# Gate tiles of a feed-forward block's pairs 3 to 10 computed by seven half-size products

## The chip, the cores and the metric

The kernel runs on one core of one Trainium2 chip. The metric is the device time of one execution in microseconds (us). Before the change it is 1895.07 us, the median of three runs (1894.93 to 1895.79).

## The reference

The program computes two transformer blocks on 512 tokens with a model width of 1024. The change touches only the feed-forward part at the end of the second block:

```python
D_FF_2 = -(-8 * D_MODEL // (3 * 256)) * 256        # 2816 = 22 tiles of 128
h2 = rms_norm(x, ln2_g[l])
x = x + (jax.nn.silu(h2 @ w_ffn_gate[l]) * (h2 @ w_ffn_up[l])) @ w_ffn_down[l]
return rms_norm(x, lnf_g)
```

All matrix products are float32 products made of three products each: a factor is split into a high part and a low part (`_hi`, `_lo`), and high by high, low by high and high by low are summed.

## The kernel before, in words

Activations lie with the model dimension over the partitions: 8 tiles (`KT`) of 128 x 512 tokens. Weights come in **slabs** of 128 x 1024 values through four buffers (slots). SP loads a slab into `slab_raw` (L297), ACT rounds it into `slab_hi` (`split_hi`, L303), POOL subtracts it into `slab_lo` in four pieces of 256 columns (`split_lo`, L310), and PE multiplies it. ACT may round slab j+4 only when PE has used slab j, and SP may load over slab j when POOL has made its low part (and, where sums are made of a slab, when DVE has read it).

The feed-forward part goes over 11 **pairs** of hidden tiles (q = 0 to 10). The list `FFN_GROUPS` sets the order. A pair has a gate group (two slabs), an up group (two slabs), and from q = 2 to q = 9 also a down group (two slabs, four output tiles of the down projection of tiles that were made before). Then four "end" groups follow. Each engine walks the same list in program order (`ffn_pe`, `ffn_act`, `ffn_dve`, `ffn_pool`), and semaphores join them.

A **plain** group (gate before the change) is 2 tiles x 8 k x 3 = 48 matmuls over 512 columns into `bank_slab[0]` and `[1]` (L321 to L323). A **fast** group (up, q > 0, before the change) is the Strassen-Winograd form of the same 2 x 2 block product: seven products over half the tokens, each 4 k x 3 matmuls over 256 columns, 84 in all (`fast_products`, L859 to L861). It uses three other banks (f_1, f_2, f_3). It needs on top:

- sums of the four quarter blocks of the two weight slabs: DVE makes four (`w_sums_first` L821 and L824, `w_sums_second` L830 and L833), ACT rounds them in two halves (`w_sums_hi`, L840), DVE makes the low parts in two halves (`w_sums_lo`, L844). Products 2 and 3 read the first half, products 4 and 7 the second. There is one set of buffers, so a half may be rounded for the next fast group only when the products that read it (3, and 7) have ended.
- six steps on DVE ("posts") that put the half results together out of the banks (L1834 to L1850). Post 1 reads f_2 after product 2, and product 4 may be added to f_2 only after post 1. ACT copies product 1 aside first (`fast_p1_copy`, L851).

After the gate tile is scaled by `r_row` (into `relu0`, `relu1`), ACT makes its tanh (`relu_squared`, L1708) and DVE `silu` (L1778). The up tile is scaled into `relu_squared`, DVE multiplies (`product`, L1785), ACT rounds (`hidden`, L1714) and DVE makes the low part (`lo`, L1791). In the down group DVE adds each finished output tile to the residual (L1797); the two banks of this group alternate, so PE starts the third tile (x = 2) when DVE has added the first (x = 0).

## Time and profile before

| | |
|---|---|
| median of 3 runs | 1895.07 us |
| profiled execution, its own time | 1895.15 us |
| its span, first to last instruction | 1893.4 us |
| granted TensorE clock over the span | 0.999 |
| feed-forward part with pairs 3 to 9, one pair | 31.86 us (1700.92 to 1732.78) |

The profile gives for each engine how long it was busy, and for each group of instructions its mean time and what ended the idle time before it. A matmul's record is longer than the distance between two starts, since matmuls are pipelined: the length of a group is read from the first start of one group to the first start of the next.

### The profile page before, as it was taken

What the parts mean: (1) busy time and instruction counts of PE and PEld (TensorE: products, weight loads), DVE (VectorE), ACT (ScalarE), POOL (GpSimd) and SP (SyncE); (2) the same over time, 40 slices, a digit from 0 to 9 for tenths busy, and PEclk for the clock granted to TensorE, in tenths of its full rate; (3) what the DMA queues carried; (4) which work ended last, traced back from release to release, by engine and by line L of the source; (5) the groups of instructions that cost most, each with busy time, mean ns of one, the idle gap of its engine ahead of it and who ended that gap; (6) DMA issues with size and microseconds to landing.
All of it is one profiled execution on the core that took longest, in us unless ns stands there. A gap on an engine that the chain in (4) does not pass through costs nothing.

```text
span 1893.4 us, 31153 instructions
## 1 busy us (share of the span) xinstructions
PE 1884.2 (100%) x11449; PEld 1595.8 (84%) x11449; DVE 1172.5 (62%) x2020; ACT 762.1 (40%) x1499; POOL 1067.6 (56%) x1239
## 2 busy tenths in 40 slices
PE   9999999999999999999999999999999999999998
PEld 7788888888888888999898888888888889888887
DVE  7876777767642147677765558788622366565552
ACT  5334433444332245333433545545422443333333
POOL 5454335543445568677766844445564676564645
PEclk9999999999999999999999999999999999999999
DMA  4312221222223432323334322122243223232322
GB/s 161 99 46 89 78 77 31 80 89 69 66 89 100 133 101 89 112 90 101 102 110 138 123 90 78 58 75 68 78 152 104 85 89 105 100 101 93 108 89 89
DMA packets 53467, 176.74 MB, mean 93 GB/s; under 512 B 7744, under 2 KB 8576, under 8 KB 53120
## 3 DMA queue, kind: packets, MB, share of 16 engines
q1 hardware_dynamic: 52880, 172.85, 28.0%
q10 hardware_dynamic: 496, 2.65, 0.4%
q8 instruction: 59, 0.97, 0.2%
q14 instruction: 32, 0.26, 0.0%
HBM read 171.26 MB, written 4.23 MB: 93 GB/s over the span
## 4 chain that ended last, share of the span: by engine, by line
PE 98%; DVE 1%; POOL 0%; DMA 0%; issue 0%; ACT 0%; DVEq 0%
PE bank L321 19%; PE bank L323 19%; PE bank L322 19%; PE bank L909 5%; PE bank L910 5%; PE bank L911 5%; PE bank L861 4%; PE bank L860 4%; PE bank L859 4%; PE bank L2012 2%; PE bank L2006 2%; PE bank L2023 1%; PE bank L2263 1%; PE bank L2250 1%; PE bank L1276 1%; PE bank L1293 1%
## 5 line engine op out<-in xcount | busy, mean ns | idle before, releaser
L310 POOL TENSOR_TENSOR slab_lo<-slab_raw,slab_hi 128x256 fp32r<-128x256 f32 x1156 | 974.4, 877 | 774.1 <-ACT slab_hi L303 774.1
L321 PE MATMUL bank<-u_hi,slab_hi 128*128 128x512 f32 x1176 | 493.1, 419 | 0.2
L323 PE MATMUL bank<-u_hi,slab_lo 128*128 128x512 f32 x1176 | 460.6, 392 | 0.0
L322 PE MATMUL bank<-u_lo,slab_hi 128*128 128x512 f32 x1176 | 459.1, 390 | 0.0
L303 ACT CAST slab_hi<-slab_raw 128x1024 fp32r<-128x1024 f32 (+1 forms) x302 | 301.4, 1011 | 135.0 <-PE bank L911 50.7
L323 PEld LDWEIGHTS bank<-u_hi,slab_lo 128*128 128x128 f32 x1176 | 220.7, 188 | 48.3
L321 PEld LDWEIGHTS bank<-u_hi,slab_hi 128*128 128x128 f32 x1176 | 221.4, 188 | 44.6 <-issue 4.1
L322 PEld LDWEIGHTS bank<-u_lo,slab_hi 128*128 128x128 f32 x1176 | 221.8, 189 | 39.1 <-issue 1.9
L909 PE MATMUL bank<-part_hi,slab_hi 128*128 128x512 f32 x384 | 149.9, 390 | 0.1
L910 PE MATMUL bank<-part_lo,slab_hi 128*128 128x512 f32 x384 | 149.7, 390 | 0.0
L911 PE MATMUL bank<-part_hi,slab_lo 128*128 128x512 f32 x384 | 149.5, 389 | 0.0
L696 DVE SCALAR_TENSOR_TENSOR mtmp<-mtmp,bank 128x512 f32<-128x512 f32 x32 | 22.0, 688 | 133.2 <-PE bank L323 133.2
L909 PEld LDWEIGHTS bank<-part_hi,slab_hi 128*128 128x128 f32 x384 | 72.2, 188 | 15.6 <-DVE residual L1032 0.6
L911 PEld LDWEIGHTS bank<-part_hi,slab_lo 128*128 128x128 f32 x384 | 72.1, 188 | 15.3
L910 PEld LDWEIGHTS bank<-part_lo,slab_hi 128*128 128x128 f32 x384 | 72.2, 188 | 13.7
L840 ACT CAST w_sums_hi<-w_sums_raw 128x1024 fp32r<-128x1024 f32 x48 | 49.3, 1049 | 84.0 <-DVE w_sums_raw L830 84.0
L859 PE MATMUL bank<-x_sums_hi,w_sums_hi 128*128 128x256 f32 x288 | 81.5, 283 | 0.0
L860 PE MATMUL bank<-x_sums_lo,w_sums_hi 128*128 128x256 f32 x288 | 81.5, 283 | 0.0
L861 PE MATMUL bank<-x_sums_hi,w_sums_lo 128*128 128x256 f32 x288 | 81.5, 283 | 0.0
L1032 DVE TENSOR_TENSOR residual<-residual,bank 128x512 f32<-128x512 f32 x64 | 43.7, 682 | 53.5 <-PE bank L911 53.5
L844 DVE TENSOR_TENSOR w_sums_lo<-w_sums_raw,w_sums_hi 128x1024 fp32r<-128x1024 f32 x48 | 65.5, 1364 | 3.9 <-ACT w_sums_hi L840 3.9
L1797 DVE TENSOR_TENSOR residual<-residual,bank 128x512 f32<-128x512 f32 (+1 forms) x41 | 27.6, 673 | 61.1 <-PE bank L911 36.8
(438 smaller groups left out, 3750.3 us busy)
## 6 DMA issues: line engine op xcount, KB each, us to landing
slab_raw<-slabs SPq DMA_DIRECT2D x302, 512.0 KB, 3.6
g_and_cum_rows<-row_store SPq DMA_DIRECT2D x7, 512.0 KB, 6.2
residual<-x_t SPq DMA_DIRECT2D x4, 512.0 KB, 5.9
residual<-x_t SPq DMA_DIRECT2D x1, 2048.0 KB, 9.1
residual_store<-residual SPq DMA_DIRECT2D x1, 2048.0 KB, 8.8
residual<-residual_store ACTq DMA_DIRECT2D x1, 2048.0 KB, 9.3
out_t<-result_tok SPq DMA_DIRECT2D x4, 256.0 KB, 2.4
out_t<-residual SPq DMA_DIRECT2D x4, 256.0 KB, 2.6
```

What stands on the lines that cost most here:

```text
L303: act.copy(w_hi[s][:, k0:KT, :], raw[s][:, k0:KT, :]).then_inc(s_hi, 1)
L310: ins = pool.tensor_tensor(w_lo[s][:, ks, :], raw[s][:, ks, :], w_hi[s][:, ks, :].bitcast(F32), ALU.subtract)
L321: pe.matmul(bank, w_hi[s][:, k, :], x_hi[:, k, :], start=first, stop=False)
L322: pe.matmul(bank, w_hi[s][:, k, :], x_lo[:, k, :], start=False, stop=False)
L323: mm = pe.matmul(bank, w_lo[s][:, k, :], x_hi[:, k, :], start=False, stop=last)
L844: dve.tensor_tensor(ws_lo[:, 2 * h:2 * h + 2], ws_raw[:, 2 * h:2 * h + 2], ws_hi[:, 2 * h:2 * h + 2].bitcast(F32), ALU.subtract).then_inc( ...
L859: pe.matmul(bank[:, t1], wh, xh, start=start and k == 0, stop=False, skip_group_check=True)
L860: pe.matmul(bank[:, t1], wh, xl, start=False, stop=False, skip_group_check=True)
L861: mm = pe.matmul(bank[:, t1], wl, xh, start=False, stop=k == QT - 1, skip_group_check=True)
L909: pe.matmul(bank, w_hi[s][:, w, :], q_hi[p % 2][:, k, :], start=k == 0, stop=False)
L910: pe.matmul(bank, w_hi[s][:, w, :], q_lo[p % 2][:, k, :], start=False, stop=False)
L911: mm = pe.matmul(bank, w_lo[s][:, w, :], q_hi[p % 2][:, k, :], start=False, stop=k == QT - 1)
```

## The change

The gate groups of q = 3 to 10 become fast groups too. The names of what runs where:

- PE: 8 gate groups of 48 matmuls over 512 columns become 8 of 84 over 256 columns. In a pair two fast groups now stand back to back, and the banks `bank_slab` serve the down groups alone.
- DVE: for a gate group two scalings (L1774) go, and eight more instructions come for the posts, four for the weight sums, two for their low parts. The weight sums of the up slabs are made between the posts of the gate group, those of the next gate slabs between the posts of the up group. The low part of the up sums' second half is the first DVE instruction of the up group, ahead of both `silu`s and post 1. The low parts of the next gate sums stand in the down group, one ahead of the first residual addition.
- ACT: one copy and two casts more for a gate group, and the rounding of the down slabs moves from the up group to the end of the gate group.
- The order of the two gate tiles turns (`ffn_side`): tile 1 is ready first.
- POOL and SP: the same order of slabs. The second slab of a fast gate group is only needed in its second half (`fast_slab_start`), so ACT and POOL split half of it. SP now also waits, before it loads over gate slabs, for the sums made of them.

```diff
-FFN_FAST = [g for g, (kind, q, _) in enumerate(FFN_GROUPS) if kind == "up" and q > 0]
+FFN_FIRST = {"gate": 3, "up": 1}
+FFN_FAST = [g for g, (kind, q, _) in enumerate(FFN_GROUPS) if kind in FFN_FIRST and q >= FFN_FIRST[kind]]
...
+        def ffn_fast(kind, q):
+            return kind in FFN_FIRST and q >= FFN_FIRST[kind]
+        def ffn_side(kind, q, i):
+            return 1 - i if ffn_fast(kind, q) else i
...
-                        if x < 2:
+                        if x < 2 and not ffn_fast("gate", 2 * q + 2 + n // QT):
                             pe.wait_ge(*ffn_scaled("gate", 2 * q + 2 + n // QT, x))
+                        elif x < 2:
+                            pe.wait_ge(*(ffn_done(q, n + x - 2) if n else ffn_done(q - 1, KT - 2 + x)))
...
+                if kind == "gate" and ffn_fast(kind, q):
+                    f = fast_of[ph_ffn, g]
+                    hi(j + LEAD)
+                    fast_p1_copy(act, f)
+                    hi(j + LEAD + 1)
+                    w_sums_hi(act, f + 1, 0)
+                    hi(j + 2 * LEAD)
+                    hi(j + 2 * LEAD + 1)
+                    tanh(q, 0)
...
                 elif kind == "up":
+                    if ffn_fast("gate", q):
+                        w_sums_hi(act, fast_of[ph_ffn, g], 1)
                     tanh(q, 1)
...
+                if ffn_fast(kind, q):
+                    f = fast_of[ph_ffn, g]
+                    dst = rel if kind == "gate" else hsq
+                    before = f + 1 if kind == "gate" or q + 1 < FF2_PAIRS and ffn_fast("gate", q + 1) else None
+                    if kind == "up":
+                        if ffn_fast("gate", q):
+                            w_sums_lo(dve, f, 1)
+                            silu(q, 0)
+                        silu(q, 1)
+                    elif before:
+                        w_sums_first(dve, ph_ffn, j + 2, before)
+                    wait_again(dve, "fast_prod", 5 * f + 2)
+                    wait_again(dve, "fast_p1", f + 1)
+                    post(dve.tensor_tensor(f_v, f_p1, f_2[:, t1], ALU.subtract))
...
                 elif kind == "down":
-                    at_pair = 2 * q + 2 + n // QT
-                    lo(at_pair, 0)
+                    pair = 2 * q + 2 + n // QT
+                    lo(pair, 0)
+                    if ffn_fast("gate", pair + 1):
+                        w_sums_lo(dve, fast_of[ph_ffn, g + 1], 0)
                     down(g, q, n, 0)
-                    lo(at_pair, 1)
+                    lo(pair, 1)
+                    down(g, q, n, 1)
+                    if ffn_fast("gate", pair + 1):
+                        w_sums_lo(dve, fast_of[ph_ffn, g + 1], 1)
```

In the changed kernel the line numbers shift: L840 is L841, L844 is L845, L303 is L304, L1708 (tanh) is L1718, L1778 (`silu`) is L1806, L1785 is L1813, L1791 (`lo`) is L1819, L1797 (residual) is L1825, and the posts L1834 to L1850 are L1849 to L1877.

**DVE, the end of a gate group and the start of its up group.** Before (`relu_168` and `relu_169` are the two gate tiles, `mtmp_71` holds product 1, L1834 is post 1 of the up group):

```order
L1774 TENSOR_TENSOR relu_168<-bank,r_row 128x512 [waits ffn_lo,slab_used]
L844 TENSOR_TENSOR w_sums_lo<-w_sums_raw,w_sums_hi 128x1024 [waits edif_then_fast_u_hi]
L1778 SCALAR_TENSOR_TENSOR relu_168<-relu_squared_170,relu_168 128x512 [waits ffn_tanh]
L1774 TENSOR_TENSOR relu_169<-bank,r_row 128x512 [waits ffn_lo,slab_used]
L1778 SCALAR_TENSOR_TENSOR relu_169<-relu_squared_171,relu_169 128x512 [waits ffn_tanh]
L1834 TENSOR_TENSOR mtmp_71<-mtmp_71,bank 128x256 [waits fk_then_fast_p1,kk_ps_then_fast_prod]
```

The same place in the changed kernel (L1869 is post 5 of the gate group, L1849 post 1 of the up group):

```order
L1869 TENSOR_TENSOR relu_169<-bank,mtmp_71 128x256 [waits slab_used]
L1871 TENSOR_TENSOR relu_169<-relu_169,r_row 128x512 [waits decay_b_then_fast_post]
L1875 TENSOR_TENSOR relu_168<-mtmp_71,bank 128x256 [waits kk_ps_then_fast_prod]
L1877 TENSOR_TENSOR relu_168<-relu_168,r_row 128x256 [waits decay_b_then_fast_post]
L845 TENSOR_TENSOR w_sums_lo<-w_sums_raw,w_sums_hi 128x1024 [waits edif_then_fast_u_hi]
L1806 SCALAR_TENSOR_TENSOR relu_169<-relu_squared_171,relu_169 128x512 [waits ffn_tanh]
L1806 SCALAR_TENSOR_TENSOR relu_168<-relu_squared_170,relu_168 128x512 [waits ffn_tanh]
L1849 TENSOR_TENSOR mtmp_71<-mtmp_71,bank 128x256 [waits fk_then_fast_p1,kk_ps_then_fast_prod]
```

Between the two gate tiles' scaling and post 1 stood one `silu`; now a low part of the sums and two `silu`s stand there.

**ACT, gate and up group of a pair.** Before (`slab_hi_53` to `_56` are the four slots, L1708 the tanh):

```order
L303 CAST slab_hi_54<-slab_raw_50 128x512 [waits slab_landed1,slab_used]
L840 CAST w_sums_hi<-w_sums_raw 128x1024 [waits kk_ps_then_fast_prod,fvt_then_fast_sum] x2
L1708 ACTIVATE relu_squared_170<-relu_168 128x512 [waits ffn_scaled]
L1708 ACTIVATE relu_squared_171<-relu_169 128x512 [waits ffn_scaled]
L851 COPY mtmp_71<-bank 128x256 [waits decay_b_then_fast_post,kk_ps_then_fast_prod]
L303 CAST slab_hi_55<-slab_raw_51 128x1024 [waits slab_landed2,slab_used]
L303 CAST slab_hi_56<-slab_raw_52 128x1024 [waits slab_landed3,slab_used]
```

In the changed kernel (from the copy of the gate group's product 1 to the first slab cast of the down group):

```order
L852 COPY mtmp_71<-bank 128x256 [waits decay_b_then_fast_post,kk_ps_then_fast_prod]
L304 CAST slab_hi_56<-slab_raw_52 128x512 [waits slab_landed3,slab_used]
L841 CAST w_sums_hi<-w_sums_raw 128x1024 [waits kk_ps_then_fast_prod,fvt_then_fast_sum]
L304 CAST slab_hi_53<-slab_raw_49 128x1024 [waits slab_landed0,slab_used]
L304 CAST slab_hi_54<-slab_raw_50 128x1024 [waits slab_landed1,slab_used]
L1718 ACTIVATE relu_squared_171<-relu_169 128x512 [waits ffn_scaled]
L841 CAST w_sums_hi<-w_sums_raw 128x1024 [waits kk_ps_then_fast_prod,fvt_then_fast_sum]
L1718 ACTIVATE relu_squared_170<-relu_168 128x512 [waits ffn_scaled]
L852 COPY mtmp_71<-bank 128x256 [waits decay_b_then_fast_post,kk_ps_then_fast_prod]
L841 CAST w_sums_hi<-w_sums_raw 128x1024 [waits kk_ps_then_fast_prod,fvt_then_fast_sum] x2
L304 CAST slab_hi_55<-slab_raw_51 128x1024 [waits slab_landed2,slab_used]
L1724 ACTIVATE part_hi_172<-relu_169 128x512 [waits ffn_act]
```

Both halves of the up sums were rounded in one go in the gate group. Now the second half is rounded after the first tanh, and the down slabs are rounded before that tanh. The last cast of the "x2" row is the next gate sums' second half, and it stands ahead of the slab cast and of `hidden` in the down group.

**DVE, the down group.** Before:

```order
L1791 SCALAR_TENSOR_TENSOR part_lo_175<-relu_169,part_hi_173 128x512 [waits ffn_hi]
L1797 TENSOR_TENSOR residual<-residual,bank 128x512 [waits qk_ps_then_down_half]
L1791 SCALAR_TENSOR_TENSOR part_lo_175<-relu_168,part_hi_173 128x512 [waits ffn_hi]
L1797 TENSOR_TENSOR residual<-residual,bank 128x512 [waits slab_used]
L1797 TENSOR_TENSOR residual<-residual,bank 128x512 [waits qk_ps_then_down_half]
```

In the changed kernel:

```order
L1819 SCALAR_TENSOR_TENSOR part_lo_175<-relu_169,part_hi_173 128x512 [waits ffn_hi]
L845 TENSOR_TENSOR w_sums_lo<-w_sums_raw,w_sums_hi 128x1024 [waits edif_then_fast_u_hi]
L1825 TENSOR_TENSOR residual<-residual,bank 128x512 [waits qk_ps_then_down_half]
L1819 SCALAR_TENSOR_TENSOR part_lo_175<-relu_168,part_hi_173 128x512 [waits ffn_hi]
L1825 TENSOR_TENSOR residual<-residual,bank 128x512 [waits slab_used]
L845 TENSOR_TENSOR w_sums_lo<-w_sums_raw,w_sums_hi 128x1024 [waits edif_then_fast_u_hi]
L1825 TENSOR_TENSOR residual<-residual,bank 128x512 [waits qk_ps_then_down_half]
```

A low part of the next gate sums now stands ahead of the first residual addition, and another ahead of the third.

## Rows read from the trace of the kernel before

**Rows 1.** The page, part 1: busy us, share of the span, instructions.
```profile
PE 1884.2 (100%) x11449; PEld 1595.8 (84%) x11449; DVE 1172.5 (62%) x2020; ACT 762.1 (40%) x1499; POOL 1067.6 (56%) x1239
```

**Rows 2.** The page, part 4: the chain that ended last, by engine.
```profile
PE 98%; DVE 1%; POOL 0%; DMA 0%; issue 0%; ACT 0%; DVEq 0%
```

**Rows 3.** Timeline of PE: gate, up, down (first, third tile), next gate.
```profile
1700.92 0.39 PE L321 MATMUL bank<-u_hi,slab_hi 128*128 128x512 f32 x1
...
1711.80 0.28 PE L859 MATMUL bank<-u_hi,slab_hi 128*128 128x256 f32 x1
...
1721.75 0.28 PE L861 MATMUL bank<-u_hi,w_sums_lo 128*128 128x256 f32 x1
1721.87 0.40 PE L909 MATMUL bank<-part_hi,slab_hi 128*128 128x512 f32 x1
...
1727.34 0.39 PE L909 MATMUL bank<-part_hi,slab_hi 128*128 128x512 f32 x1
...
1732.78 0.39 PE L321 MATMUL bank<-u_hi,slab_hi 128*128 128x512 f32 x1
```

**Rows 4.** Instructions of L859: duration ns min/median/max, first and last start.
```profile
L859 PEld LDWEIGHTS bank<-x_sums_hi,w_sums_hi x288: 192/192/192, 741.9 to 1844.5; 128*128 128x128 f32 x144
```

**Rows 5.** Timeline of DVE, end of an up group and start of down.
```profile
1720.63 0.42 DVE L1843 TENSOR_TENSOR relu_squared<-bank,mtmp 128x256 f32<-128x256 f32 x1 [1.02 <-PE bank L861]
1721.09 1.30 DVE L1845 TENSOR_TENSOR relu_squared<-relu_squared,r_row 128x512 f32<-128x512 f32 x1
1722.42 1.12 DVE L1785 TENSOR_TENSOR relu<-relu,relu_squared 128x512 f32<-128x512 f32 x1
1723.46 0.41 DVE L1848 TENSOR_TENSOR relu_squared<-mtmp,bank 128x256 f32<-128x256 f32 x1
1723.90 0.52 DVE L1850 TENSOR_TENSOR relu_squared<-relu_squared,r_row 128x256 f32<-128x256 f32 x1
1724.45 0.69 DVE L1785 TENSOR_TENSOR relu<-relu,relu_squared 128x512 f32<-128x512 f32 x1
1725.06 0.69 DVE L1791 SCALAR_TENSOR_TENSOR part_lo<-relu,part_hi 128x512 fp32r<-128x512 f32 x1
1725.66 0.68 DVE L1797 TENSOR_TENSOR residual<-residual,bank 128x512 f32<-128x512 f32 x1
```

**Rows 6.** Timeline of ACT, the same pair.
```profile
1704.73 2.01 ACT L840 CAST w_sums_hi<-w_sums_raw 128x1024 fp32r<-128x1024 f32 x2 [2.99 <-DVE w_sums_raw L830]
...
1712.72 0.63 ACT L1708 ACTIVATE relu_squared<-relu 128x512 f32<-128x512 f32 x1 [4.41 <-DVE relu L1774]
...
1719.19 1.05 ACT L303 CAST slab_hi<-slab_raw 128x1024 fp32r<-128x1024 f32 x1 [3.50 <-PE bank L861]
1723.57 0.63 ACT L1714 ACTIVATE part_hi<-relu 128x512 fp32r<-128x512 f32 x1 [3.33 <-DVE relu L1785]
```

**Rows 7.** Timeline of POOL, the same pair, and all its slab pieces.
```profile
1714.82 9.32 POOL L310 TENSOR_TENSOR slab_lo<-slab_raw,slab_hi 128x256 fp32r<-128x256 f32 x12 [10.68 <-ACT slab_hi L303]
1725.22 6.49 POOL L310 TENSOR_TENSOR slab_lo<-slab_raw,slab_hi 128x256 fp32r<-128x256 f32 x8 [1.08 <-ACT slab_hi L303]
```

**Rows 8.** All slab pieces of POOL, as in rows 4.
```profile
L310 POOL TENSOR_TENSOR slab_lo<-slab_raw,slab_hi x1156: 717/741/1773, 13.6 to 1872.9; 128x256 fp32r<-128x256 f32 x193
```

**Rows 9.** Timeline of DVE, gate group: sums and low parts.
```profile
1701.72 0.69 DVE L821 TENSOR_TENSOR w_sums_raw<-slab_raw 128x512 f32<-128x512 f32 x1
1702.33 1.23 DVE L824 TENSOR_TENSOR w_sums_raw<-slab_raw,slab_raw 128x512 f32<-128x512 f32 x1
1707.56 1.22 DVE L844 TENSOR_TENSOR w_sums_lo<-w_sums_raw,w_sums_hi 128x1024 fp32r<-128x1024 f32 x1
```

**Rows 10.** Instructions of L844, as in rows 4.
```profile
L844 DVE TENSOR_TENSOR w_sums_lo<-w_sums_raw,w_sums_hi x48: 1207/1218/1761, 733.4 to 1835.0; 128x1024 fp32r<-128x1024 f32 x48
```

**Rows 11.** Instructions of L1791, as in rows 4.
```profile
L1791 DVE SCALAR_TENSOR_TENSOR part_lo<-relu,part_hi x22: 679/684/1226, 1554.5 to 1852.2; 128x512 fp32r<-128x512 f32 x22
```

**Rows 12.** Windows: busy us (instructions) by engine, granted clock, DMA share, GB/s.
```profile
1700.00:1862.00 162.00, 162.00 (x913) 142.73 (x912) 90.89 (x130) 54.23 (x68) 89.34 (x111) 1.00 0.30 98
```

More of the change, by code:

```diff
@@ L1721, in ffn_act @@
                 j = 2 * g
-                if kind == "gate":
+                if kind == "gate" and ffn_fast(kind, q):
[7 more added lines that the diff above has]
+                    tanh(q, 0)
+                elif kind == "gate":
                     hi(j + LEAD)
@@ L1821, in ffn_dve @@
                     gate(g, q, 1)
-                elif kind == "up" and q == 0:
+                elif kind == "up":
                     silu(q, 1)
```

104 lines of the change are left out of this document (58 added, 46 removed).

## Prediction

> **What bounds the kernel now.** I read the page's busy times first: PE is busy for 100% of the span, DVE for 62%, POOL for 56%, ACT for 40% [rows 1]. The chain that ended last lies on PE for 98% [rows 2], and in the stretch of the change PE has no idle time at all at a granted clock of 1.00, which is the level of 2.4 GHz [rows 12]. So fewer PE microseconds count in full, and so does every wait that PE gets. The question is what slack DVE, ACT and POOL have in one pair, which the timelines answer.
>
> **What PE saves.** A plain gate group lasts from 1700.92 to 1711.80, 10.88 us, so 0.227 us for each of 48 matmuls. A fast up group lasts from 1711.80 to 1721.87, 10.07 us, so 0.120 us for each of 84 [rows 3]. A gate group that becomes fast therefore saves 0.81 us, and eight of them 6.5 us. Seven eighths of the columns cost 93% of the time, not 87.5%, because a half-size matmul costs more than half: this is all that there is to gain. The Trainium skill ("TensorE: Matmul & The Clock Gate", section "Back-to-back issue gap") gives columns / 2.4 GHz + 2.5 ns for a warm gap, so 215.8 and 109.2 ns. By it the saving would be 48 x 215.8 less 84 x 109.2 ns, an estimate of 1.19 us a pair and 9.5 us in all. The rows have 227 and 120 ns, and they decide.
>
> **What a contended DVE instruction costs.** A DVE instruction of 128x512 takes 0.69 us, but with both inputs in SBUF it takes 1.12 to 1.30 us while POOL makes slab pieces [rows 5, 9]; scalar_tensor_tensor is struck too (L1791: 0.68 in the median, 1.23 at most) [rows 11]. The 1024-wide `w_sums_lo` takes 1.22, at most 1.76 us [rows 10]: the surcharge is the same 0.54, not twice the time, so DVE waits for one POOL piece (0.74 us) and then runs at full speed. POOL pieces in turn reach 1.77 us [rows 8]. Instructions that read a bank are not struck (0.41 to 0.42 us at 256 columns in the same stretch) [rows 5]. The Trainium skill says the same and it speaks against this change ("SBUF — State Buffer", section "Who interferes with whom"): a DVE instruction with two SBUF inputs contends with a GpSimd instruction that reads SBUF, and the loser blocks for all of it. With a whole piece of 0.74 us in place of 0.54 for each link below, the sum would be about 6 us higher; the trace has 0.54.
>
> **First new wait: product 4 of the up group.** I count from the first matmul of the up group. Products start every 12 x 0.12 = 1.44 us, so product 4 is due at 4.32. It needs post 1, which DVE reaches only after the low part of the sums' second half and both `silu`s. A matmul's record ends 0.28 us after its start [rows 3], and the waiter starts some 0.04 us later.
> - Product 6 of the gate group ends at -1.28. Post 5 runs from -1.24, the scaling from -0.78; it takes 1.30 with POOL at work and ends at 0.52 (the up group of before shows exactly this in L1843 and L1845, before 1721.87 [rows 5]).
> - ACT: first tanh 0.55 to 1.18, then the rounding of the second half, 1.05 us with a start some 0.09 before the end of the one ahead, to 2.14 [rows 6].
> - DVE has done post 6 and the short scaling by 1.4. `w_sums_lo` runs 2.18 to 3.94 (1.76), the `silu`s to 5.08 and 6.22 (1.23 each), post 1 from 6.13 to 6.55.
> - PE then needs the release and a weight load of 0.19 [rows 4]: product 4 starts at 6.78, **2.46 us late**.
>
> With POOL idle the same chain is: scaling to -0.09, tanh to 0.57, rounding to 1.53, `w_sums_lo` 1.57 to 2.79, `silu`s to 3.39 and 3.99, post 1 to 4.32, PE at 4.55, **0.23 us late**. The end that counts is where POOL is. ACT rounds the first down slab when product 5 of the gate group ends, at -2.72 (before it starts at once there, 1719.19 [rows 6]), to -1.64. From -1.6 POOL has two whole slabs, eight pieces at about 0.70 us free [rows 7, 8], so to +4.0 at least, and each DVE instruction that it lets pass pushes it further, beyond the last `silu`. So all four links meet POOL, and I take 2.46. Eight times: **19.7 us**.
>
> **Second new wait: third tile of the down group.** Counted from the first matmul of the down group, it is due at 5.47 (1727.34 less 1721.87 [rows 3]). Before, the first residual addition runs 3.79 to 4.47 [rows 5]: 0.8 us of slack after the 0.23 for release and load. Now ACT rounds the gate sums' second half first, which waits for product 7 of the up group: 0.20 to 1.25, the slab to 2.21, `hidden` to 2.75. DVE: `lo` 2.79 to 3.48 free (4.02 contended), `w_sums_lo` to 4.61 (5.69), the addition to 5.21 (6.29), PE at 5.44 (6.52). **0 to 1.05 us late.** POOL starts on the slab at 2.25, so it is at work, but with how much of a piece left is luck; I take two thirds, 0.7. The first of the eight down groups still has the old order in its up group, where POOL runs twelve pieces into the down group [rows 7] and the last `product` ends only at 3.27 (1725.14 less 1721.87 [rows 5]), so each step is some 0.4 to 0.6 later; 1.3 there. Together 7 x 0.7 + 1.3 = **6.2 us**.
>
> **What costs nothing.** In the gate group DVE has the first residual work and two weight sums (0.69 to 1.23 each [rows 9]) before post 1 is ready at 3.1, and the other two sums before product 4 ends at 5.9; PE needs post 1 at 4.32, so about 1 us is spare. In the up group the sums stand behind post 1 and find time after it. ACT's surplus, one copy of 256 columns and two casts of 1.05 us a pair, is far from 31.86 us. The gate's second slab is split by half, which frees two POOL pieces. Loads run slabs ahead: gate slabs are loaded over the last up slabs from mid gate group, a whole up group ahead of their sums. The low part that stands ahead of the third residual addition ends before that tile does. If one of these covers were gone it would cost its overrun, tenths of a microsecond in each of eight pairs.
>
> **Sum.** -6.5 + 19.7 + 6.2 = +19.4 us. The profiled execution took 1895.15 us for a span of 1893.4; it becomes 1914.6, and since the median of the runs is 0.08 us lower, 1914.5 us. A pair grows from 31.86 to 31.86 - 0.81 + 2.46 + 0.7 = 34.2 us.
>
> **Bounds.** With all links free: -6.5 + 8 x 0.23 = -4.6, so 1890.5. With all contended: -6.5 + 19.7 + 8 x 1.05 + 0.6 = +22.2, so 1917.3.
>
> **The rivals.**
> - *Both waits as walked*, +14 to +23: chance 0.74. For it: the rows on the surcharge and POOL's place.
> - *Partly contended*: POOL and DVE fall into step so that `silu` starts just ahead of a piece (the median of L1791 is the free 0.68 although POOL is often at work beside it [rows 11]). Each free link gives back 0.54, for eight pairs 4.3 us. With two or three free and a smaller second wait: +3 to +14, say 1904. Chance 0.13.
> - *Faster*: POOL is not at work in the start of the up group, because the two slab casts come later than I think or its pieces end early. Then the walk gives 1890.5. It decides at a sum of new waits below 0.81 us a pair, so with product 4 late by under 0.6; three of the four surcharges would have to be absent. Against it: the cast is released by product 5, as in the row of before. Chance 0.08.
> - *A further wait or a lower clock*: repeated gaps of 2.5 us might take TensorE to its level of 1.2 GHz. The stretch of before has no such gap and clock 1.00 throughout [rows 12], so no row shows it. One group of 10 us at half clock a pair would give 80 us more; even a tenth of that, or a POOL run that grows until a down slab's low part is late, gives 1922 or more. Chance 0.05.
>
> **Numbers.** The likeliest case alone is 1909 to 1918. The range for eight in ten reaches into the partly contended case: 1904 to 1918.5. A change of 0.2%, 3.8 us, is about what a measurement tells from none. Faster by more than that: 0.07. Within: 0.04. Slower: 0.89.
>
> **What would show it.** In the changed profile: fast gate groups of 10.07 us between starts; PE idle once in each up group before product 4, some 2.4 us, released by DVE's post 1; `w_sums_lo` at the start of the up group at 1.76 and the `silu`s at 1.2 us; PE idle some 0.7 us before the third tile of the down group, released by a residual addition; a pair of 34.2 us; clock still 1.00. The forecast is wrong if `w_sums_lo` starts well before 2.2 us into the up group, if the `silu`s there take 0.69 us, or if POOL has no slab then.

## The result, and the profile after

The changed kernel takes 1917.14 us in the median of four runs (1915.48 to 1919.48). The kernel before takes 1895.22 us in four runs beside it. The ratio is 1.0116, with an interval of 1.0099 to 1.0134: slower, by 21.9 us. The forecast was 1914.5 us, in a range of 1904.0 to 1918.5. The profiled execution took 1915.48 us for a span of 1913.7 us.

The page of the changed kernel, part 1 (busy us, share of the span, instructions) and part 4 (the chain that ended last, by engine):

```profile
PE 1884.0 (98%) x11737; PEld 1605.3 (84%) x11737; DVE 1238.9 (65%) x2116; ACT 775.4 (41%) x1523; POOL 1082.1 (57%) x1223
...
PE 92%; DVE 5%; ACT 1%; issue 1%; POOL 0%; DMA 0%; DVEq 0%; ACTq 0%
```

Beside [rows 1] and [rows 2]: the chain lay on PE for 98%, now for 92%, and DVE has 5%. Part of the chain has moved from PE to work that was hidden before. PE's waits show how long it waits for that work (us in total, times, longest one):

```profile
PE bank L860 <- DVE mtmp L1849: 15.9, 8, 2.0
PE bank L910 <- DVE residual L1825: 4.6, 8, 2.3
PE bank L2111 <- DVE inv_t_full L2500: 1.7, 1, 1.7
```

The first two rows are the two new waits: product 4 waits for post 1 (L1849) once in each of eight pairs, and the third tile of the down group waits for a residual addition (L1825) in each of eight down groups. The third row is at the very start of the program, and the kernel before has the same wait there (1.7 us). The timeline of PE over one pair (start us, us of one; in brackets the idle time ahead of it and what ended it):

```profile
1711.68 0.28 PE L860 MATMUL bank<-u_hi,slab_hi 128*128 128x256 f32 x1
...
1721.76 0.28 PE L860 MATMUL bank<-u_hi,slab_hi 128*128 128x256 f32 x1
...
1725.96 0.28 PE L862 MATMUL bank<-x_sums_hi,w_sums_lo 128*128 128x256 f32 x1
1728.22 0.36 PE L860 MATMUL bank<-x_sums_hi,w_sums_hi 128*128 128x256 f32 x1 [1.99 <-DVE mtmp L1849]
...
1734.05 0.40 PE L910 MATMUL bank<-part_hi,slab_hi 128*128 128x512 f32 x1
...
1740.00 0.50 PE L910 MATMUL bank<-part_hi,slab_hi 128*128 128x512 f32 x1 [0.33 <-DVE residual L1825]
...
1745.58 0.28 PE L860 MATMUL bank<-u_hi,slab_hi 128*128 128x256 f32 x1
```

Read by the distances between starts, as [rows 3] were: the gate group now lasts 10.08 us (10.88 before), the up group 12.29 (10.07), the down group 11.53 (10.91). The pair has grown from 31.86 to 33.90 us. Product 4 was due 0.12 us after 1725.96 and came at 1728.22, 2.14 us late. The bracket says 1.99, less than that, because the record of the matmul ahead lasts longer than the distance to the next start.

Two more places make up the difference. The first of the eight down groups takes 15.16 us (1594.88 to 1610.04), where it took 10.91 before. It has the longest wait, 2.5 us between starts beyond the usual distance, and then something that the trace of before does not show at all (timeline of PE):

```profile
1600.12 0.39 PE L912 MATMUL bank<-part_hi,slab_lo 128*128 128x512 f32 x1
1602.85 0.50 PE L910 MATMUL bank<-part_hi,slab_hi 128*128 128x512 f32 x1 [2.35 <-DVE residual L1825]
...
1604.87 0.63 PE L911 MATMUL bank<-part_lo,slab_hi 128*128 128x512 f32 x1
1605.29 0.63 PE L912 MATMUL bank<-part_hi,slab_lo 128*128 128x512 f32 x1
```

The windows of the same stretch (busy us by engine with instructions, then the granted clock, DMA share, GB/s; the first row ends ahead of it):

```profile
1598.00:1603.00 5.00, 2.65 (x13) 1.88 (x12) 4.96 (x6) 1.85 (x3) 5.00 (x5) 1.00 0.37 118
1603.50:1607.50 4.00, 4.00 (x13) 3.08 (x12) 1.90 (x3) 0.00 (x0) 4.00 (x5) 0.59 0.47 161
```

PE is busy all the time from 1603.50, yet its starts are 0.42 us apart in the rows above instead of 0.227, and the granted clock is 0.59: for some 3 us TensorE is at its level of 1.2 GHz. It costs 1.5 us: that is what a pair with such a stretch takes more than a pair without one in e3 and e8 below. The text calls it a slow stretch from here on. How often it happens is counted at the end of the experiments.

The account of the profiled span, 1893.4 to 1913.7 us, so +20.3:

| term | forecast | measured |
|---|---|---|
| gate groups, 8 x 0.80 | -6.5 | -6.4 |
| up groups, 8 x 2.22 | +19.7 | +17.8 |
| down groups, 7 x 0.62 | +4.9 | +4.3 |
| the first down group, 15.16 less 10.91, without the slow clock | +1.3 | +2.75 |
| slow clock after it | 0 | +1.5 |
| the part begins later (1594.43 to 1594.88) | 0 | +0.45 |
| sum | +19.4 | +20.4 |

The median is 1.7 us above this execution: the other three took 1916.51, 1917.77 and 1919.48 us at clocks of 0.997, 0.997 and 0.996, where the profiled one has 0.999. They have no profile. The experiments show what a clock of 0.996 is made of in an execution that has one.

### The profile page after: what moved, and what is told of

It reads as the page before. It is cut to its first block, busy times and chain, and to the rows that moved or that the text cites. A ratio compares the mean times of both kernels' runs of the same rounds, so it can differ in the third digit from the quotient of the medians.

```text
span 1913.7 us, 31897 instructions
## 1 busy us (share of the span) xinstructions
PE 1884.0 (98%) x11737; PEld 1605.3 (84%) x11737; DVE 1238.9 (65%) x2116; ACT 775.4 (41%) x1523; POOL 1082.1 (57%) x1223
## 4 chain that ended last, share of the span: by engine, by line
PE 92%; DVE 5%; ACT 1%; issue 1%; POOL 0%; DMA 0%; DVEq 0%; ACTq 0%
PE bank L322 17%; PE bank L324 17%; PE bank L323 17%; PE bank L860 5%; PE bank L862 5%; PE bank L861 5%; PE bank L910 4%; PE bank L911 4%; PE bank L912 4%; PE bank L2065 2%; PE bank L2059 2%; DVE w_sums_lo L845 1%; PE bank L2076 1%; PE bank L2316 1%; DVE relu L1806 1%
## 5 line engine op out<-in xcount | busy, mean ns | idle before, releaser
L322 PE MATMUL bank<-u_hi,slab_hi 128*128 128x512 f32 x1048 | 443.4, 423 | 0.2
L324 PE MATMUL bank<-u_hi,slab_lo 128*128 128x512 f32 x1048 | 410.8, 392 | 0.0
L323 PE MATMUL bank<-u_lo,slab_hi 128*128 128x512 f32 x1048 | 409.2, 390 | 0.0
L304 ACT CAST slab_hi<-slab_raw 128x1024 fp32r<-128x1024 f32 (+1 forms) x302 | 298.7, 999 | 89.7 <-PE bank L324 49.2
L324 PEld LDWEIGHTS bank<-u_hi,slab_lo 128*128 128x128 f32 x1048 | 196.7, 188 | 43.4
L322 PEld LDWEIGHTS bank<-u_hi,slab_hi 128*128 128x128 f32 x1048 | 197.3, 188 | 39.6 <-issue 4.1
L860 PE MATMUL bank<-x_sums_hi,w_sums_hi 128*128 128x256 f32 x384 | 109.2, 284 | 15.9 <-DVE mtmp L1849 15.9
L841 ACT CAST w_sums_hi<-w_sums_raw 128x1024 fp32r<-128x1024 f32 x64 | 66.9, 1049 | 142.0 <-DVE w_sums_raw L831 128.1
L861 PE MATMUL bank<-x_sums_lo,w_sums_hi 128*128 128x256 f32 x384 | 108.6, 283 | 0.0
L862 PE MATMUL bank<-x_sums_hi,w_sums_lo 128*128 128x256 f32 x384 | 108.6, 283 | 0.0
L845 DVE TENSOR_TENSOR w_sums_lo<-w_sums_raw,w_sums_hi 128x1024 fp32r<-128x1024 f32 x64 | 92.5, 1445 | 6.8 <-ACT w_sums_hi L841 6.8
L860 PEld LDWEIGHTS bank<-x_sums_hi,w_sums_hi 128*128 128x128 f32 x384 | 73.6, 192 | 17.3 <-issue 17.3
```

The source lines that it names most:

```text
L304: act.copy(w_hi[s][:, k0:KT, :], raw[s][:, k0:KT, :]).then_inc(s_hi, 1)
L322: pe.matmul(bank, w_hi[s][:, k, :], x_hi[:, k, :], start=first, stop=False)
L323: pe.matmul(bank, w_hi[s][:, k, :], x_lo[:, k, :], start=False, stop=False)
L324: mm = pe.matmul(bank, w_lo[s][:, k, :], x_hi[:, k, :], start=False, stop=last)
L845: dve.tensor_tensor(ws_lo[:, 2 * h:2 * h + 2], ws_raw[:, 2 * h:2 * h + 2], ws_hi[:, 2 * h:2 * h + 2].bitcast(F32), ALU.subtract).then_inc( ...
L860: pe.matmul(bank[:, t1], wh, xh, start=start and k == 0, stop=False, skip_group_check=True)
```

## The experiments

**The theories.** Theory A is that of the forecast: the waits come from the chain of `w_sums_lo`, two `silu`s and post 1, and its length comes from the order of the instructions and from POOL, whose slab pieces stretch each DVE instruction with two inputs in SBUF. It says that either remedy helps, less POOL work in that place or another order. Against it stands the view that POOL has no part in it and the order alone counts, or that DVE has too little room for the added work, so that a wait taken away in one place returns in another (Rival B in the expectations, each time with what it would give). Theory C is about the rest: an idle gap of some 2 us can be followed by a slow stretch of TensorE, a cost by itself beyond the gap. Its rival, D, is that times differ between executions for some other reason.

The rows of the changed kernel by which A is read. DVE, from the end of a gate group on (the up group starts at 1721.76):

```profile
1720.98 1.22 DVE L1871 TENSOR_TENSOR relu<-relu,r_row 128x512 f32<-128x512 f32 x1
...
1723.83 1.64 DVE L845 TENSOR_TENSOR w_sums_lo<-w_sums_raw,w_sums_hi 128x1024 fp32r<-128x1024 f32 x1 [0.76 <-ACT w_sums_hi L841]
1725.39 2.35 DVE L1806 SCALAR_TENSOR_TENSOR relu<-relu_squared,relu 128x512 f32<-128x512 f32 x2
1727.67 0.41 DVE L1849 TENSOR_TENSOR mtmp<-mtmp,bank 128x256 f32<-128x256 f32 x1
...
1736.87 0.80 DVE L1819 SCALAR_TENSOR_TENSOR part_lo<-relu,part_hi 128x512 fp32r<-128x512 f32 x1 [0.66 <-ACT part_hi L1724]
1737.59 1.76 DVE L845 TENSOR_TENSOR w_sums_lo<-w_sums_raw,w_sums_hi 128x1024 fp32r<-128x1024 f32 x1
1739.27 0.68 DVE L1825 TENSOR_TENSOR residual<-residual,bank 128x512 f32<-128x512 f32 x1
```

ACT and POOL at the same place:

```profile
1719.08 1.05 ACT L304 CAST slab_hi<-slab_raw 128x1024 fp32r<-128x1024 f32 x1 [1.72 <-PE bank L862]
...
1722.77 1.03 ACT L841 CAST w_sums_hi<-w_sums_raw 128x1024 fp32r<-128x1024 f32 x1
...
1720.20 8.13 POOL L311 TENSOR_TENSOR slab_lo<-slab_raw,slab_hi 128x256 fp32r<-128x256 f32 x8 [4.48 <-ACT slab_hi L304]
```

POOL's eight pieces run from 1720.20 to 1728.33. That covers the chain from the scaling to the end of post 1 at 1728.08.

### e1: less POOL work in that place

For the down slabs of the pairs with a fast gate POOL makes only the last of four low pieces; the other three are left out. The last pair's down slabs belong to an end group, which the edit doesn't touch.

```diff
-                    split_lo(pool, ph_ffn, 0, j + LEAD, fast_slab_start(ph_ffn, j + LEAD))
+                    g = (j + LEAD) // 2
+                    light = FFN_GROUPS[g][0] == "down" and ffn_fast("gate", FFN_GROUPS[g - 1][1])
+                    split_lo(pool, ph_ffn, 0, j + LEAD, 3 * QT // 2 if light else fast_slab_start(ph_ffn, j + LEAD))
```

> The changed kernel, but POOL makes only the last of the four low pieces of each down slab of pairs 3 to 9 (three quarters of those low parts are left out of the result). All else, the order on DVE and ACT too, is as it was. Theory A (DVE's instructions with two SBUF inputs wait for POOL's pieces): the wait before product 4 of the up group falls from 2.15 to about 0.3 us, w_sums_lo (L845) at the start of the up group takes 1.22 us and the silus 0.69; the wait of the third down tile stays at about 0.5, since the pieces at work there are those of the gate slabs. Total about 1902 us. Rival B (the order of DVE and ACT alone makes product 4 late, the durations matter little): the wait stays above 1.5 us and the total at 1912 or more.

Measured: 1902.30 us in one run, so 14.8 us less than the changed kernel's median. The waits of PE:

```profile
PE bank L910 <- DVE residual L1825: 4.6, 8, 2.3
PE bank L860 <- DVE mtmp L1849: 2.0, 1, 2.0
```

The timeline of DVE with the same chain (its up group starts at 1715.18), and under it that of POOL:

```profile
1714.39 0.69 DVE L1871 TENSOR_TENSOR relu<-relu,r_row 128x512 f32<-128x512 f32 x1
...
1716.72 1.22 DVE L845 TENSOR_TENSOR w_sums_lo<-w_sums_raw,w_sums_hi 128x1024 fp32r<-128x1024 f32 x1 [0.47 <-ACT w_sums_hi L841]
1717.87 1.28 DVE L1806 SCALAR_TENSOR_TENSOR relu<-relu_squared,relu 128x512 f32<-128x512 f32 x2
1719.07 0.41 DVE L1849 TENSOR_TENSOR mtmp<-mtmp,bank 128x256 f32<-128x256 f32 x1
...
1713.62 0.74 POOL L311 TENSOR_TENSOR slab_lo<-slab_raw,slab_hi 128x256 fp32r<-128x256 f32 x1 [4.48 <-ACT slab_hi L304]
1715.06 0.75 POOL L311 TENSOR_TENSOR slab_lo<-slab_raw,slab_hi 128x256 fp32r<-128x256 f32 x1 [0.70 <-ACT slab_hi L304]
```

No instruction of PE, ACT or DVE was changed, and yet the scaling takes 0.69 instead of 1.22 us, `w_sums_lo` 1.22 instead of 1.64, the two `silu`s 1.28 instead of 2.35. In seven pairs product 4 is only 0.13 us late, too little to be listed as a wait. The wait stays in the last, the one pair that kept its POOL work. A pair lasts 31.87 us. The wait in the down group stays as it was, since the slabs made beside it are not the ones lightened. So POOL makes some 2 us of the chain, which is 0.53 + 0.42 + 1.07 us in the three rows: Theory A holds for the first wait, and the view that POOL has no part in it does not.

### e2: another order, with POOL as it is

Both `silu`s go behind post 1. Only DVE's order changes.

```diff
                         if ffn_fast("gate", q):
                             w_sums_lo(dve, f, 1)
-                            silu(q, 0)
-                        silu(q, 1)
                     elif before:
...
                     post(dve.tensor_tensor(f_v, f_p1, f_2[:, t1], ALU.subtract))
+                    if kind == "up":
+                        if ffn_fast("gate", q):
+                            silu(q, 0)
+                        silu(q, 1)
```

> Only the two silus of an up group move behind its post 1. Theory A (product 4 waits for post 1, which waits in DVE's queue behind both silus): the wait at product 4 goes, but post 2 now stands behind the silus and the next sums, so a wait of about 1.4 us comes before product 6; the wait in the down group stays at 0.5 to 0.75. Total about 1907 us. Rival B (product 4 is late because the low part of the sums comes late, not because of the silus): product 4 stays late by 1 us or more and nothing appears at product 6; total about 1915 us.

Measured: 1902.95 us in one run. PE's waits:

```profile
PE bank L860 <- DVE mtmp L1857: 5.5, 7, 0.8
PE bank L910 <- DVE residual L1825: 4.0, 8, 1.7
```

The row of PE's timeline where product 6 starts:

```profile
1724.30 0.39 PE L860 MATMUL bank<-x_sums_hi,slab_hi 128*128 128x256 f32 x1 [0.78 <-DVE mtmp L1857]
```

The wait for post 1 is gone. Post 2 is now late instead: product 6 waits for the second post (L1857), 0.94 us between starts beyond the usual distance, because the two `silu`s and two weight sums (L822, L825) stand ahead of it. 1.4 us were expected there. The total is 4 us below what was expected, for three reasons: this wait is shorter; the last pair, which makes no sums for a next gate, has none (its up group lasts 10.08 us); and the first down group lasts 12.90 us where it was 15.16, with a wait 0.6 us shorter and no slow stretch behind it. The pair is 32.72 us, where it was 33.90. The wait moved and shrank: this order alone is worth 1.2 us a pair. That the sums have to go further back too is what e4 tries.

### e3: the down group alone

The low part of the next gate sums' first half goes behind the first residual addition.

```diff
                     lo(pair, 0)
+                    down(g, q, n, 0)
                     if ffn_fast("gate", pair + 1):
                         w_sums_lo(dve, fast_of[ph_ffn, g + 1], 0)
-                    down(g, q, n, 0)
                     lo(pair, 1)
```

> Only in the down group: the low part of the next gate sums' first half moves behind the first residual addition. Theory A (that low part makes the addition late): the wait before the third tile falls from 0.48 to 0 in seven down groups and from 2.5 to about 0.5 in the first, a wait of up to 0.2 may come at the fourth tile; the wait at product 4 stays at 2.15. With the long gap of 2.5 us gone, the stretch of slow matmuls behind it (starts 0.43 us apart, TensorE's level of 1.2 GHz) goes too. Total about 1909 us. Rival B (the addition is late because of ACT, which casts the sums and the slab ahead of hidden): the wait stays above 0.3 in the seven; total 1914 or more.

Measured: 1914.26 us in one run, 5 us above what was expected. PE's waits:

```profile
PE bank L860 <- DVE mtmp L1849: 15.9, 8, 2.0
PE bank L910 <- DVE residual L1825: 0.7, 1, 0.7
```

PE's timeline, the starts of three gate groups in a row:

```profile
1743.26 0.28 PE L860 MATMUL bank<-u_hi,slab_hi 128*128 128x256 f32 x1
...
1778.03 0.28 PE L860 MATMUL bank<-u_hi,slab_hi 128*128 128x256 f32 x1
...
1811.30 0.28 PE L860 MATMUL bank<-u_hi,slab_hi 128*128 128x256 f32 x1
```

As for the wait the expectation was right: it is gone in seven down groups, and 0.8 us are left in the first. But the two pairs shown are 34.77 and 33.27 us long, with the same waits. Five of the pairs are long, and in each of them the starts after product 4's are 0.21 us apart for some 3 us instead of 0.12. These are slow stretches of TensorE at the 2 us gap, each worth 1.5 us. There are five, and the expectation had counted on none: 7.5 us more. Against that the part begins 1.15 us earlier than in the profile of the changed kernel (1593.73 for 1594.88), and each of the seven down groups is shorter by 0.62 us (10.91) and not only by the 0.48 of its wait. Together that leaves the 5 us that were missed. So a gap costs more than its length, at times.

### e4: all moves together

On ACT the first tanh goes behind the rounding of the second half of the sums. On DVE the `silu`s go behind post 1 as in e2, the next gate slabs' sums all behind post 3, and their low parts behind the second and the third residual addition.

```diff
                     hi(j + 2 * LEAD)
                     hi(j + 2 * LEAD + 1)
-                    tanh(q, 0)
...
                     if ffn_fast("gate", q):
                         w_sums_hi(act, fast_of[ph_ffn, g], 1)
+                        tanh(q, 0)
                     tanh(q, 1)
...
-                    elif before:
-                        w_sums_first(dve, ph_ffn, j + 4, before)
...
                     elif before:
+                        w_sums_first(dve, ph_ffn, j + 4, before)
                         w_sums_second(dve, ph_ffn, j + 4, before)
...
                     lo(pair, 0)
-                    if ffn_fast("gate", pair + 1):
-                        w_sums_lo(dve, fast_of[ph_ffn, g + 1], 0)
                     down(g, q, n, 0)
                     lo(pair, 1)
                     down(g, q, n, 1)
                     if ffn_fast("gate", pair + 1):
-                        w_sums_lo(dve, fast_of[ph_ffn, g + 1], 1)
+                        w_sums_lo(dve, fast_of[ph_ffn, g + 1], 0)
                     down(g, q, n, 2)
+                    if ffn_fast("gate", pair + 1):
+                        w_sums_lo(dve, fast_of[ph_ffn, g + 1], 1)
                     down(g, q, n, 3)
```

> Four moves together, no work changed: on ACT the first tanh behind the rounding of the up sums' second half; on DVE the silus behind post 1, the next gate sums behind post 3, and their low parts behind the second and third residual addition. By theory A each chain then ends ahead of PE: no wait at products 4 or 6 and none in seven of the down groups; the first down group may wait up to 2.4 us, since POOL still runs its old order there. 1895.2 - 6.5 + 2.4 = 1891 us, faster than both kernels. Rival B (DVE is simply overloaded in a pair of two fast groups, and a wait moved comes back elsewhere): PE idle of 1 us or more a pair at another place, total 1900 or more.

Measured: a median of 1889.90 us in ten runs (1889.61 to 1891.11) beside 1894.84 us for the kernel before. The ratio is 0.9974 (0.9964 to 0.9983): faster by 4.9 us. The only wait of PE in this part:

```profile
PE bank L910 <- DVE residual L1825: 1.3, 1, 1.3
```

The window over the part (columns as above):

```profile
1600.00:1870.00 270.00, 268.78 (x1817) 250.15 (x1818) 218.16 (x308) 104.07 (x140) 182.45 (x186) 1.00 0.29 98
```

PE's timeline, the starts of two gate groups in a row:

```profile
1668.92 0.28 PE L860 MATMUL bank<-u_hi,slab_hi 128*128 128x256 f32 x1
...
1699.98 0.28 PE L860 MATMUL bank<-u_hi,slab_hi 128*128 128x256 f32 x1
```

A pair is 31.06 us, 0.80 below before, which is the saving of the gate group and nothing else. POOL and DVE do the same work as in the changed kernel, and the `silu`s still take 1.87 us together beside POOL instead of 1.28. So the work fits; it was only in the wrong order, and Rival B's overloaded DVE is ruled out. Which of the moves could be left out was not run.

### e5: the down slabs rounded later

The other way to take POOL out of the start of the up group: ACT's two casts of the down slabs go back into the up group, where they stood before the change.

```diff
                     w_sums_hi(act, f + 1, 0)
-                    hi(j + 2 * LEAD)
-                    hi(j + 2 * LEAD + 1)
                     tanh(q, 0)
...
-                    if not ffn_fast("gate", q):
-                        hi(j + LEAD)
-                        hi(j + LEAD + 1)
+                    hi(j + LEAD)
+                    hi(j + LEAD + 1)
```

> The changed kernel with one part of it undone: ACT casts the two down slabs in the up group again (behind the copy of product 1), not at the end of the gate group. No work differs. Theory A (the first wait comes from POOL's pieces of these slabs beside DVE's chain): the wait before product 4 falls from 2.15 to 0 to 0.3 us, as in the run with one piece for each down slab; but POOL is now at work in the down group, so the wait before the third down tile grows in every pair from 0.5 to about 2.5 us, as in the first down group. Total about the same, 1912 to 1916. Rival B (the first wait depends on DVE's order alone): product 4 stays 2.15 late and the down wait stays, no change at either place.

Measured: 1916.93 us in one run. PE's waits in this part:

```profile
PE bank L910 <- DVE residual L1822: 16.4, 8, 2.3
```

POOL's timeline in one pair:

```profile
1659.87 8.36 POOL L311 TENSOR_TENSOR slab_lo<-slab_raw,slab_hi 128x256 fp32r<-128x256 f32 x8 [9.36 <-ACT slab_hi L304]
1669.15 10.71 POOL L311 TENSOR_TENSOR slab_lo<-slab_raw,slab_hi 128x256 fp32r<-128x256 f32 x10 [0.92 <-ACT slab_hi L304]
```

The wait for post 1 is gone, as in e1, and the same time comes back in the down groups. The up group starts at 1656.54 and the down group at 1666.82: POOL now works from the one into the other with a single pause of 0.92 us, and stretches the `product`s to 1.11, the `lo` to 1.23 and `w_sums_lo` to 1.75 us there. The wait for the residual addition grows from 4.6 to 16.4 us in all. The third tile is 1.9 to 2.5 us late, where about 2.5 was expected, and the total is 0.9 us above the expected range: four slow stretches came, where the profile of the changed kernel has one. Theory A again, from its other side: POOL's pieces cost their surcharge in the two places where they were put beside a chain without slack.

### e6 and e9: the gaps filled

To test Theory C alone, PE gets work in the gap that changes nothing else: 12 matmuls of 256 columns ahead of product 4's wait, into a bank that nobody reads at that time. In e9 there are also 14 in the first down group.

```diff
             product(f_3, sums(f_u1), x_sum(x_t1), True).then_inc(again("fast_prod"), 1)
+            if ph is not ph_mlp and ffn_fast("gate", FFN_GROUPS[j // 2][1]) and FFN_GROUPS[j // 2][0] == "up":
+                for k in range(12):
+                    pe.matmul(bD[:, t1], w_hi[sa][:, k % QT, :], u_hi[:, k % QT, t1], start=True, stop=True,
+                              skip_group_check=True)
```

> The changed kernel with 12 more matmuls of 256 columns (1.44 us) into an unused bank in each fast pair's up group, ahead of the wait for product 4; their results are not used. Theory C (gaps of over 2 us on PE now and then make the granted clock fall to 1.2 GHz for some 3 us, which the profiled execution shows once and the slower executions more often): the matmuls fit into the wait, whose idle remainder is about 0.7 us; the end of the wait does not move, and the mean granted clock is 0.998 to 0.999 in every execution, the times lie within about 1.5 us of each other at 1913.5 to 1916 (the first down group's gap of 2.5 us remains). Rival D (the spread of 4 us between executions is other noise, or the clock falls whatever PE does): clocks and times vary as before, 1915.5 to 1919.5. If the 12 matmuls cost time of their own, the total rises by up to 11 us.

Measured: a median of 1914.73 us in four runs (1913.84 to 1916.56) beside 1894.59, a ratio of 1.0107 (1.0092 to 1.0122). The granted clocks were 0.998 to 0.999. The times spread over 2.7 us, where Theory C expected 1.5 and Rival D 4. The waits:

```profile
PE bank L914 <- DVE residual L1829: 4.6, 8, 2.3
PE bank L860 <- DVE mtmp L1853: 4.5, 8, 0.6
```

The gap before product 4 is 0.56 us by PE's rows, and no slow stretch follows any of the eight. One is left in the profile, after the 2.3 us of the first down group, which this kernel doesn't fill. The changed kernel's median came from other runs, so this alone doesn't settle it; e8 and e9 are the comparison on one chip.

> The filled kernel, with 14 more matmuls of 256 columns (into the unused bank, results not used) in the first down group too, ahead of the wait for its third tile, so that no gap of PE in this part is above about 1 us. Theory C: the granted clock never falls here, every execution at 0.999, the median at 1912 to 1914, which is 3 to 5 us below the changed kernel, although PE does more work. Rival D: clocks fall as often as before, the median stays at 1914.5 to 1917.

Measured: a median of 1914.30 us in four runs (1913.77 to 1915.10), ratio 1.0101 (1.0084 to 1.0117), clocks 0.999 to 1.000. That is 0.3 us above the expected 1912 to 1914. Its waits:

```profile
PE bank L860 <- DVE mtmp L1857: 4.5, 8, 0.6
PE bank L914 <- DVE residual L1833: 3.0, 8, 0.7
```

The window from the end of the first down group to the end of the program (the clock reads 0.99 because it is low in the last 4 us, as it is at the end of each of these programs; up to 1905 us it is 1.00):

```profile
1604.00:1912.00 308.00, 294.13 (x1993) 270.89 (x1992) 213.96 (x312) 107.93 (x146) 175.25 (x185) 0.99 0.28 91
```

### e8: the changed kernel again

This is the changed kernel without an edit, on the same chip as e9.

> The changed kernel once more, for more executions with the granted clock of each, on the same chip as the next run. Theory C (gaps over 2 us make the granted clock fall now and then): a median near 1917 with executions spread over some 4 us, and mean clocks from 0.995 to 0.999, the lower the slower. Rival D (other noise): times do not follow the clock.

Measured: a median of 1918.39 us in four runs (1916.61 to 1920.58) beside 1895.32, ratio 1.0121 (1.0104 to 1.0138), clocks 0.996 to 0.997. The window over the same stretch:

```profile
1604.00:1912.00 308.00, 287.70 (x1901) 263.99 (x1899) 213.65 (x313) 107.90 (x146) 175.53 (x186) 0.98 0.27 86
```

PE's timeline at one of its gaps:

```profile
1626.72 0.36 PE L860 MATMUL bank<-x_sums_hi,w_sums_hi 128*128 128x256 f32 x1 [1.98 <-DVE mtmp L1849]
...
1627.04 0.41 PE L862 MATMUL bank<-x_sums_hi,w_sums_lo 128*128 128x256 f32 x1
```

With 110 more matmuls, e9 is 4.1 us faster than the changed kernel, and the two sets of runs don't overlap. The profile of e8 has three slow stretches, that of e9 none. One lies in the first down group; the two pairs of e8 that hold the others are 35.37 and 35.44 us long, and its pairs without one are 33.88 to 33.91, as e9's are (33.90 to 33.93). The two profiled executions differ by 4.95 us: three slow stretches of 1.5, and 0.48 by which e9's part begins earlier. So the slow clock by itself makes nearly all of the difference, and Theory C holds.

### e7: one more move

e4 with one more move, and the edit is shown against e4: in the first down group, whose up group still has the casts of the down slabs in the old place, the first residual addition goes ahead of the `lo`.

```diff
                     pair = 2 * q + 2 + n // QT
+                    if not ffn_fast("gate", pair):
+                        down(g, q, n, 0)
                     lo(pair, 0)
-                    down(g, q, n, 0)
+                    if ffn_fast("gate", pair):
+                        down(g, q, n, 0)
```

> The reordered kernel, and in the first down group alone DVE adds the first residual tile before it makes the low part of the hidden tile. Theory A: the addition no longer stands behind work that waits for POOL, so the last wait of 1.4 us falls to about 0.2 to 1.0; everything else as in the reordered kernel. Total 1889.0 to 1889.7, against 1889.9. Rival B: down group's later steps are made late instead, and the total does not move.

Measured: a median of 1889.09 us in seven runs (1888.55 to 1890.17) beside 1894.59, a ratio of 0.9971 (0.9960 to 0.9982): faster by 5.5 us. The window over the eight pairs:

```profile
1604.00:1860.00 256.00, 256.00 (x1763) 239.57 (x1762) 212.48 (x300) 99.39 (x132) 171.09 (x172) 1.00 0.30 101
```

PE has no idle time at a clock of 1.00. Of the 6.4 us that the products save, 5.5 arrive in the medians, with an interval of 3.4 to 7.6. The profile shows where some of the rest is: the first down group takes 11.33 us, 0.42 more than before and 1.13 less than in e4. The medians of e4 and e7 are 0.8 us apart and their intervals overlap, so that e7 is the faster of the two is not shown by the times.

**How often the clock fell.** Gaps of at least 1.7 us in this part by PE's rows (the idle time in brackets), and slow stretches in the granted clock of the same profile:

| kernel | gaps | slow stretches | profiled us |
|---|---|---|---|
| changed | 9 | 1 | 1915.48 |
| e8, the same | 9 | 3 | 1918.74 |
| e3 | 8 | 5 | 1914.26 |
| e5 | 8 | 4 | 1916.93 |
| e1 | 2 | 2 | 1902.30 |
| e6 | 1 | 1 | 1915.08 |
| e2 | 1 | 0 | 1902.95 |
| e4, e7, e9 | 0 | 0 | 1890.22, 1888.69, 1913.79 |

Each slow stretch lies at one of these gaps, and the profiles without such a gap have none. With gaps it is not the same number even for the same kernel. In these profiles two gaps in five had one.

## Why the prediction was right, and where it was off

The forecast of 1914.5 us lies 2.6 us below the median and 1.0 us below the profiled execution. Its likeliest case, both waits as walked, is what happened: the mechanism was right. That the number came so close is in part luck, since errors of up to 1.9 us cancel (below).

- **What PE saves.** 0.81 us a gate group was forecast, 0.80 is shown, both by 10.08 us in the profile after and by the pair of 31.06 us in e4. The figure of the Trainium skill ("TensorE: Matmul & The Clock Gate", section "Back-to-back issue gap") would have given 1.19 us, and by it e4 would be at some 30.7 us a pair, an estimate. That section gives the figure for an isolated matmul; in this stream each matmul has its own weight load, the starts are 0.227 and 0.120 us apart, and the measurement decides.
- **The first wait.** Counted from the up group's first matmul: `w_sums_lo` was to start at 2.18 and take 1.76 us, and it started at 2.07 and took 1.64. The `silu`s were to end at 6.22 and ended at 5.98, post 1 was to start at 6.13 and started at 5.91, product 4 was to start at 6.78 and started at 6.46. The walk is right link by link. Two sizes were off by a tenth each, and one by 0.09: product 4 starts 0.14 us after post 1's end, not 0.23. With the 0.08 us that PE loses behind the gap the term is 2.22 for 2.46, and 17.8 us for 19.7.
- **What makes the chain long.** The claim that POOL stretches all four links was argued from [rows 5, 8, 11] and is now shown by e1: with three of four pieces gone, product 4 comes 0.13 us late, where the walk with POOL idle gave 0.23. The rule of the Trainium skill ("SBUF — State Buffer", section "Who interferes with whom") is that a DVE instruction with two SBUF inputs and a GpSimd instruction that reads SBUF contend, and that the loser blocks. e1 and e5 agree: the instructions are short where POOL is idle and long where it works. The size was that of the rows and not a whole piece of 0.74 us: 0.53 for the scaling, 0.42 for `w_sums_lo`, 0.54 for each `silu`.
- **The second wait.** 0.7 us a down group was guessed between 0 and 1.05; 0.48 is what the third tile is late, and 0.62 what the group grew. In the first down group 1.3 was forecast; the third tile came 2.5 late and the group grew by 2.75 without the slow clock. This is the forecast's weakest term. The prediction's step "each step is some 0.4 to 0.6 later" mis-sized it. The steps lay further back, and every one met POOL: `lo` ran from 4.42 to 5.65 us after the group's start, `w_sums_lo` until 7.32, and PE came at 7.97 where it was due at 5.47.
- **What costs nothing.** In the gate group no wait of PE is to be seen, as forecast. e2 shows how little cover there was in the up group: the sums behind post 1 cost nothing as long as post 1 was the late one; with the `silu`s ahead of them they made product 6 wait 0.94 us a pair.
- **The clock.** "Clock still 1.00" is the step that failed. A lower clock was a rival at 0.05, priced by whole groups at half clock, 80 us or a tenth of it. What came is smaller and more frequent: one slow stretch of 1.5 us in the profiled execution, and three in the execution that e8 profiled. In the median of the runs it makes some 3 to 4 us: 4.1 by e8 against e9, and 3.2 by the median of 1917.14 against the profiled 1915.48 less its one stretch. This is why the median lies above the sum of the waits. The executions without a profile are judged by their mean clock alone.
- **The errors cancel.** The up groups were forecast 1.9 us too dear, the seven down groups 0.6, and the first down group 1.45 too cheap, so that all waits together were 1.0 us too dear; the clock then added more than that.

The 0.45 us by which the part begins later is not shown to be the change's. The changed kernel itself has 1594.88 us and, in e8, 1595.06; e1, e3, e6 and e9, whose program is the same up to there, have 1594.30, 1593.73, 1594.29 and 1594.58, on both sides of the 1594.43 of before.

What stays open: no run shows why one gap is followed by a slow stretch and the next, as long, is not.

## What to carry to other kernels

A change that saves on the bounding engine and adds on another has to be walked through instruction by instruction from the last thing that the other engine gets to the first thing that the bounding one needs: DVE had 35% of the span free, and PE lost some 18 of the 22 us to a chain of four of its instructions. Such a chain is mended by order before it is mended by work: put what the bounding engine waits for first and all that only later groups need behind it. The same work, reordered, made a loss of 21.9 us into a gain of 5.5. And look at what a third engine does beside the chain: POOL's pieces were never waited for by PE and yet made 2 of the 6 us after which product 4 could start.

## What the runs showed of the hardware beyond expectation

- Gaps of 1.7 to 2.35 us of PE, in a stream that was otherwise dense, came with a stretch of some 3 us at its lower clock level in 16 of 38 cases of these profiles. Each cost 1.5 us on top of the gap (pairs of 34.77 against 33.27, 35.37 against 33.90). Matmuls without a use in the gap took it away (1918.39 to 1914.30 us).
- The surcharge that POOL's pieces put on one DVE instruction with both inputs in SBUF is about the same whatever the length of the latter: at most 0.54 us for `w_sums_lo` at 1024 columns (1.22 to 1.76) and for the `lo` at 512 (0.69 to 1.23), 0.53 to 0.61 for the scaling at 512 (0.69 to 1.22, and 1.30 in [rows 5]). It holds for tensor_tensor and scalar_tensor_tensor alike. DVE instructions with one input in a bank stayed at 0.40 to 0.43 us at 256 columns and 0.67 to 0.69 at 512 beside POOL.
- The distance from a late DVE instruction's end to the matmul that waited for it was 0.05 to 0.06 us behind a residual addition and 0.14 to 0.15 us behind post 1, less than a weight load of 0.19 us [rows 4]. The matmul's record starts 0.00 to 0.03 us after that of its weight load (after post 1's end at 1728.08 us the load starts at 1728.19 and the matmul at 1728.22). So the prediction's full load between release and matmul was too much.
